# First two experts' rows by TensorE, latents without the wait for cleared rows

**Profiler page.** How to read it: one execution, slowest core, us unless ns; L and a number is a source line. 1 busy time by engine, 2 the same in 40 slices (tenths; PEclk the granted TensorE clock), 3 DMA queues, 4 the chain that set the end, 5 groups by cost and what they waited for, 6 DMA issues and landing times.

```text
span 2521.1 us, 29041 instructions
## 1 busy us (share of the span) xinstructions
PE 2253.5 (89%) x11240; PEld 1803.0 (72%) x11240; DVE 1316.9 (52%) x2235; ACT 1085.8 (43%) x1746; POOL 176.0 (7%) x171
## 2 busy tenths in 40 slices
PE   7899797499894799989899999999998898999999
PEld 4788666355451678778778887877877687788787
DVE  1325354578775463475555553345447555555533
ACT  2424262277664345354443332245447445433322
POOL 2100100211111010210000001012000000000100
PEclk8899899699997899999999999999999999999999
DMA  7327411699996211102223222231110122233221
GB/s 229 126 94 175 105 68 74 271 344 382 380 385 250 69 34 34 67 17 101 67 67 100 93 92 100 100 130 46 63 51 1 67 101 67 67 100 101 100 91 77
DMA packets 137919, 308.23 MB, mean 122 GB/s; under 512 B 16643, under 2 KB 84227, under 8 KB 124815
## 3 DMA queue, kind: packets, MB, share of 16 engines
q1 hardware_dynamic: 118384, 242.32, 26.9%
q0 software_dynamic: 19392, 63.98, 8.4%
HBM read 275.25 MB, written 38.33 MB: 124 GB/s over the span
## 4 chain that ended last, share of the span: by engine, by line
PE 54%; DVE 8%; ACT 4%; issue 2%; DMA 0%; POOL 0%; DVEq 0%; POOLq 0%; ACTq 0%
PE bank L349 15%; PE bank L350 15%; PE bank L351 15%; PE bank L345 6%; PE bank L789 2%; PE bank L558 1%; ACT w_hi L512 1%; DVE w_lo L422 1%; DVE w_lo L519 1%; DVE prob_df L857 0%; ACT w_hi L417 0%; DMA rows<-rows_out,dest 0%; DVE prob_ml L2361 0%; DVE r L2044 0%; DVE o_df L891 0%
## 5 line engine op out<-in xcount | busy, mean ns | idle before, releaser
L422 DVE TENSOR_TENSOR w_lo<-raw,w_hi 128x2048 fp32r<-128x2048 f32 (+1 forms) x107 | 247.3, 2312 | 393.9 <-ACT w_hi L417 393.9
L417 ACT CAST w_hi<-raw 128x2048 fp32r<-128x2048 f32 (+1 forms) x107 | 202.6, 1894 | 406.1 <-PE bank L351 406.1
L349 PE MATMUL bank<-hT_hi,w_hi 128*128 128x512 f32 x888 | 349.2, 393 | 0.0
L350 PE MATMUL bank<-hT_lo,w_hi 128*128 128x512 f32 x888 | 348.0, 392 | 0.0
L351 PE MATMUL bank<-hT_hi,w_lo 128*128 128x512 f32 x888 | 347.6, 391 | 0.0
L349 PE MATMUL bank<-w_hi,hT_hi 128*128 128x512 f32 (+4 forms) x832 | 302.2, 363 | 11.4 <-DVE hT_lo L576 3.9
L351 PE MATMUL bank<-w_hi,hT_lo 128*128 128x512 f32 (+4 forms) x832 | 300.8, 362 | 0.0
L350 PE MATMUL bank<-w_lo,hT_hi 128*128 128x512 f32 (+4 forms) x832 | 300.4, 361 | 0.0
L349 PEld LDWEIGHTS bank<-hT_hi,w_hi 128*128 128x128 f32 x888 | 168.5, 190 | 36.6 <-issue 1.7
L351 PEld LDWEIGHTS bank<-hT_hi,w_lo 128*128 128x128 f32 x888 | 168.3, 189 | 35.6
L350 PEld LDWEIGHTS bank<-hT_lo,w_hi 128*128 128x128 f32 x888 | 168.3, 190 | 34.5
(11 more groups left out here) (596 smaller groups left out, 3774.0 us busy)
## 6 DMA issues: line engine op xcount, KB each, us to landing
gate_up<-in_w_experts SPq DMA_DIRECT2D x64, 1024.0 KB, 25.9
raw<-in_ffn_w_up SPq DMA_DIRECT2D x88, 512.0 KB, 4.4
down<-in_w_experts SPq DMA_DIRECT2D x32, 1024.0 KB, 27.8
raw<-in_ffn_w_down SPq DMA_DIRECT2D x22, 1024.0 KB, 4.7
rows_in<-qB POOLq DMA_DIRECT2D x1, 12032.0 KB, 64.2
raw<-in_ev_w_in SPq DMA_DIRECT2D x10, 1024.0 KB, 4.9
xg<-rows_in POOLq DMA_DIRECT2D x32, 256.0 KB, 8.7
rows_out<-yo POOLq DMA_DIRECT2D x32, 256.0 KB, 6.6
```

The lines of the kernel that those rows point to most:

```text
L349: pe.matmul(dst, w[0], m[0], start=start, stop=False)
L350: pe.matmul(dst, w[0], m[1], start=False, stop=False)
L417: a.copy(h.hi[:, 0:n], raws[i % N_RAW][:, 0:n]).then_inc(*SCALAR.up("w hi", i))
L422: v.tensor_tensor(h.lo[:, 0:n], raws[i % N_RAW][:, 0:n], h.hi[:, 0:n].bitcast(F32), ALU.subtract).then_inc(*VECTOR.up("w lo", i))
```

**Starting point.**

| what | value |
|---|---|
| median of 3 runs | 2522.74 us |
| profiled execution | 2522.87 us |
| its span | 2521.1 us |
| PE busy | 2253.5 us (89%) |
| DVE busy | 1316.9 us (52%) |
| ACT busy | 1085.8 us (43%) |
| POOL busy | 176.0 us (7%) |

**Computes.**

```python
def mla_mixer(h_c, ...):                       # C
    c_q, c_kv, k_rope = jnp.split(h_c, [Q_LORA, Q_LORA + KV_LORA], axis=-1)
    q = (rms_norm(c_q, q_norm_g) @ w_uq).reshape(Bsz, T, C_HEADS, C_NOPE + C_ROPE)
    kv = (rms_norm(c_kv, kv_norm_g) @ w_ukv).reshape(Bsz, T, C_HEADS, C_NOPE + C_V)
    ...
def hierarchical_moe(h, ...):
    ...
    top_val, top_idx = lax.top_k(e_logits, TOP_K)
    ...
    rows = x_pad[row_tok].reshape(n_blocks, ROW_BLK, D)
    def block_ffn(args):
        xb, e = args
        return (jax.nn.silu(xb @ w_gate[e]) * (xb @ w_up[e])) @ w_down[e]
    ys = lax.map(block_ffn, (rows, block_expert)).reshape(P, D) * row_w[:, None]
    out = jnp.zeros((n_tok + 1, D), ys.dtype).at[row_tok].add(ys)[:n_tok]
```

**Patch.** TensorE takes the rows of experts 0 and 1 from `x` itself: VectorE writes `hot_rows`, ones where a token's place (first or second choice) equals one of the 128 rows, and `tensor_first_rows` multiplies `x` with it, which gives the turned rows at once. GpSimd fetches rows only from expert 2 on. The splitting of the first expert's weights moves ahead, between the operations of the route stage. The scatter stays. In stage C the wait for the clearing moves from before the latents to the copies into `qC` and `kC`, whose unused 32 partitions are zeroed by DMA from the cleared `rows_in` instead of by GpSimd's memsets.

```diff
 def gpsimd_b / scalar_b / vector_b: at the end
-            g.wait_ge(*after("cleared"))
-            a.wait_ge(*after("cleared"))
-            v.wait_ge(*after("cleared"))
 def gpsimd_c(g):
             meet(g, "B")
-            g.memset(qC[C_QK:, :, :], 0.0).then_inc(*GPSIMD.up())
-            g.memset(kC[C_QK:, :, :], 0.0).then_inc(*GPSIMD.up("C", "zero"))
+            g.wait_ge(*after("cleared"))
+            spare = P - C_QK
+            for dst in (qC, kC):
+                g.dma_start(dst[C_QK:, :, :].rearrange("p h t -> p (h t)"),
+                            x_dram[0:spare * C_HEADS * T // D, :].rearrange("(p r) d -> p (r d)", p=spare)).then_inc(
+                                *ZERO_IN.up("C", "zero"))
 turned_heads(b) of scalar_c and of vector_c:
+                a.wait_ge(*after("cleared"))
+                v.wait_ge(*after("cleared"))
 def gpsimd_route(g):
             end("O", "pool")
+            end("route", "pool")
...
-            end("route", "pool")
 def scalar_route(a):
             scalar_turn(a, "route", KD, hT)
+            scalar_halves(a, FIRST, 0, (0,))
             a.wait_ge(*after("route", "sum"))
             a.copy(lgT[:, :], banks.of("route")[0:NG + NE, :]).then_inc(*SCALAR.up("lgT"))
+            scalar_halves(a, FIRST, 0, (1,))
 def vector_route(v):
+            for a0 in range(0, AHEAD * ROWS, NE):
+                v.tensor_scalar(places[:, a0:a0 + NE], iota, float(a0), None, ALU.add).then_inc(*VECTOR.up())
+            vector_halves(v, FIRST, 0, (0,))
...
             own(v, VECTOR).tensor_copy(dest[:, :], dest_f[:, :, :].rearrange("p c b -> p (c b)")).then_inc(*VECTOR.up("dest"))
+            for b in range(NB):
+                hot_of = hot_rows[:, b, :]
+                v.tensor_scalar(hot_of, places[:, :], dest_f[:, 0, b:b + 1], None, ALU.is_equal).then_inc(*VECTOR.up())
+                own(v, VECTOR).scalar_tensor_tensor(hot_of, places[:, :], dest_f[:, 1, b:b + 1], hot_of, ALU.is_equal,
+                                                    ALU.add).then_inc(*VECTOR.up("hot rows", b))
+            vector_halves(v, FIRST, 0, (1,))
+        def tensor_first_rows(pe):
+            for half in range(2):
+                bank = take(pe, (FIRST.tag, "rows", half), (FIRST.tag, "xg lo", AHEAD - 1))
+                for k in range(KD // 2):
+                    k0 = half * KD // 2 + k
+                    if half + k == 0:
+                        for b in range(NB):
+                            pe.wait_ge(*after("hot rows", b))
+                    product(pe, bank[:, k * AHEAD * ROWS:(k + 1) * AHEAD * ROWS],
+                            [(x[:, b, k0 * P:(k0 + 1) * P], hot_rows[:, b, :]) for b in range(NB)], FIRST.tag, "rows", half)
 def tensor_experts(pe, z):
-            tensor_xg(pe, z, first)
+            if z is FIRST:
+                tensor_first_rows(pe)
+            else:
+                tensor_xg(pe, z, first)
             tensor_gate_up(pe, z, first)
-            tensor_xg(pe, z, first + 1)
+            if z is not FIRST:
+                tensor_xg(pe, z, first + 1)
+        def scalar_first_rows(a):
+            for half, j, part, k in first_rows_turned():
+                a.wait_ge(*after(FIRST.tag, "rows", half))
+                a.copy(xgT[j][:, k, 0, :], part).then_inc(*SCALAR.up("first hi", half))
+        def vector_first_rows(v):
+            for half, j, part, k in first_rows_turned():
+                v.wait_ge(*after("first hi", half))
+                v.tensor_tensor(xgT[j][:, k, 1, :], part, xgT[j][:, k, 0, :].bitcast(F32),
+                                ALU.subtract).then_inc(*VECTOR.up(FIRST.tag, "xg lo", j))
 scalar_experts (vector_experts likewise), before the loop:
+            if z is FIRST:
+                scalar_halves(a, z, first + 1, (0,))
+                scalar_first_rows(a)
+                scalar_halves(a, z, first + 1, (1,))
+                low_rows(first)
+            else:
...
 def tensor_moe(pe):
-            meet(pe, "route")
 def gpsimd_moe(g):
-            for j in range(N_XG):
+            for j in from_dram(FIRST)[0:N_XG]:
                 gpsimd_rows(g, FIRST, j)
```

More of the change, by code:

```diff
@@ L267, in build @@
         NEAR_IN, T5_IN = ([landing(f"{n}{i}") for i in range(2)] for n in ("near", "t5_"))
-        WR_IN, CLEAR = landing("w_route"), landing("cleared")
+        WR_IN, CLEAR, ZERO_IN = landing("w_route"), landing("cleared"), landing("zero")
         SCATTER = [landing(f"scattered{i}") for i in range(8)]
@@ L1530, in build @@
         NE, NG = N_EXPERTS, N_GROUPS
+        AHEAD = 2
         GU, DOWN = KD * 2 * D_EXPERT, 2 * D
@@ L1569, in build @@
         dest_f = mem.tile("dest_f", [P, 2, NB])
+        places = mem.tile("places", [P, AHEAD * ROWS])
         assert mem.at <= y_at + NB * D * 4
+        hot_rows = region(y_at + N_YO * D * 4 + 2 * D_EXPERT * 4).tile("hot_rows", [P, NB, AHEAD * ROWS])
         iota = con("iota")
@@ L1581, in sync_down, with from_dram @@
             sp.dma_start(down_tiles[j % N_DOWN][:, :], src).then_inc(*z.down[j % N_DOWN].up(z.tag, "down in", j))
+        def from_dram(z):
+            return z.blocks[AHEAD:] if z is FIRST else z.blocks
         def gpsimd_rows(g, z, j):
-            if j - N_XG >= z.blocks[0]:
+            if j - N_XG >= from_dram(z)[0]:
                 g.wait_ge(*after(z.tag, "xg read", j - N_XG))
@@ L1590, in gpsimd_experts @@
             for j in z.blocks:
-                if j + N_XG <= z.blocks[-1]:
+                if j in from_dram(z) and j + N_XG <= z.blocks[-1]:
                     gpsimd_rows(g, z, j + N_XG)
@@ L1812, in tensor_experts, with scalar_halves @@
                 tensor_down(pe, z, j)
-        def scalar_halves(a, z, j):
-            for h in range(2):
+        def scalar_halves(a, z, j, parts=(0, 1)):
+            for h in parts:
                 a.wait_ge(*after(z.tag, "gu in", j, h))
@@ L1820, in scalar_halves, with vector_halves @@
                     *z.S.up(z.tag, "gu hi", j, h))
-        def vector_halves(v, z, j):
-            for h in range(2):
+        def vector_halves(v, z, j, parts=(0, 1)):
+            for h in parts:
                 c = slice(h * GU // 2, (h + 1) * GU // 2)
@@ L1830, in rows_turned, with first_rows_turned @@
             return z.banks.of(z.tag, "xg", j)[:, :].rearrange("p (k r) -> p k r", k=KD)
+        def first_rows_turned():
+            for half in range(2):
+                bank = banks.of(FIRST.tag, "rows", half)[:, :].rearrange("p (k a r) -> p k a r", k=KD // 2, a=AHEAD)
+                for j in range(AHEAD):
+                    yield half, j, bank[:, :, j, :], slice(half * KD // 2, (half + 1) * KD // 2)
+        def scalar_first_rows(a):
[7 more added lines that the diff above has]
+                                ALU.subtract).then_inc(*VECTOR.up(FIRST.tag, "xg lo", j))
         def scalar_experts(a, z):
@@ L1850, in silu @@
                 a.activation(gate_of, gate_of, ACT.Silu).then_inc(*z.S.up(z.tag, "silu", j))
[L1851 to L1855, removed]
+            if z is FIRST:
[4 more added lines that the diff above has]
+            else:
+                scalar_halves(a, z, first)
+                turned(first)
+                scalar_halves(a, z, first + 1)
+                low_rows(first)
+                turned(first + 1)
             silu(first)
@@ L1894, in hidden_rows @@
                 v.tensor_tensor(hid[:, :], gsum[:, 0:D_EXPERT], gsum[:, D_EXPERT:], ALU.mult).then_inc(*z.V.up(z.tag, "hid", j))
[L1895 to L1899, removed]
+            if z is FIRST:
+                vector_halves(v, z, first + 1, (0,))
+                vector_first_rows(v)
+                vector_halves(v, z, first + 1, (1,))
+                sums(first)
+            else:
+                vector_halves(v, z, first)
+                turned(first)
+                vector_halves(v, z, first + 1)
+                sums(first)
+                turned(first + 1)
             hidden_rows(first)
```

**Outcome.** Run time went down by 0.91%.

The changed kernel takes 2499.27 us, the median of 4 runs (2496.55 to 2502.95), beside 2522.34 us for the kernel before in 4 runs. The ratio is 0.9909, with a 95% interval of 0.9898 to 0.9921: 23.0 us less (19.9 to 25.7). The profiled execution took 2497.83 us.

A forecast was written before the change was run, and what follows sets the result against it. The prediction took TensorE to stand still for a DMA in two stretches, with the experts' stretch behind bound by DMA. It summed 2522.7 - 8 (latents) - 12 (experts) = 2503 us, range 2495 to 2512.

The forecast's parts named there:

- The latents: Before stage C's turn: first latent blocks normalized during the projection, only the last block's chain (6 us) left; gain 8 us.
- The zeros by DMA: Stage C: about 1 MB of zeros by DMA after the clearing, needed only at 326.32, so no wait at attention.
- The rival: Stage C: zeros take some 64 us, attention starts 20 us late, about 2523 us; slower given 0.03.
- The first rows: After the destinations: places 2.6 us, 32 picking products 9.7 us (up to 14); first expert at 487, before 495.34.
- The second expert: Behind the first expert: its product no longer waits for its turned rows, another 3 us.
- the 12 us forecast for both experts: Start of the experts' stage: earlier first expert plus 3 us at the second, taken as 12 us.
- The gain holds in a stage bound by DMA because the refill of the weight ring moves too: Experts' stage: refill, at 501.59 before, waits for the first expert's product and moves forward too, so the 12 us should hold.

The follow-up runs named there:

- the latents alone: The kernel before with only the change of stages B and C, first two experts' rows still by DMA: 2513.67 us, ratio 0.9967.
- the rows alone: The changed kernel with stages B and C as before, so stage C waits for the clearing again: 2513.39 us, ratio 0.996.

**Why the prediction was right.**

The main cause of the 23.0 us is two waits of TensorE that hung on DMAs and were shortened: before the latents are turned, 13.87 to 4.31 us, and from the destinations to the first expert's product, 23.52 to 13.52 us. Each part of the change was run alone: the latents alone took 8.3 us off (interval 4.8 to 11.9), the rows alone 10.1 us (6.6 to 13.6). The forecast was 2503 us, within 2495 to 2512; measured were 2499.27 us.

The two waits make 19.6 of the 25.1 us by which the profiled span shrank, where 8 + 12 = 20 were forecast. The other 5.5 us lie elsewhere: 1.9 in the clock of the 24 products from the latents, 0.9 ahead of stage C, 1.6 between the attention of stage C and the destinations, 0.3 in the experts and 0.9 behind them. No run ties them to the change, and one speaks against it: the changed kernel with only the first refill held back has the same code up to the first expert, and there the 24 products took 11.07 us and the first expert's product came 4.8 us later (476.21 instead of 471.41). That the measured time lies 4 us below the forecast is thus not explained by the change.

- **The latents, forecast 8 us.** Right in mechanism, and close in size: 8.3 us alone. The prediction took 6 us for the chain of the last latent block (copy, squares, root, scaling); TensorE's wait for it is 4.3 us, in all four kernels that have this part, so 9.6 us of wait went instead of 8. The trace of the changed kernel shows 12.4 us at the attention, but 0.9 of them were there before stage C and about 2 came from TensorE's clock in that execution. The 24 products behind the turn took 8.83 us there, 10.72 before, 10.80 with the latents' part alone, and again 8.83 with the rows' part alone, behind a wait of 15.61 us.
- **The zeros by DMA, forecast as no wait.** Right. The zeros for the unused partitions of `qC` and `kC` are issued at 281.87 and 282.38 and landed 5.8 us behind; the attention that needs them starts at 313.96. The rival, that they take the clearing's 64 us and stall the attention, did not happen: 1 MB was to be written and not 12.
- **The first rows, forecast 8.3 us of the 12.** The prediction put the first expert's product at 487 instead of 495.3; it came 10.0 us earlier against the destinations. The ones at the places took 2.4 us (forecast 2.6), the 32 products that pick the rows 9.60 us (forecast 9.7), and TensorE waited 1.24 us for the splitting of the result. The fit of the 9.7 is luck: its price of 0.30 us a product came from six records of three products in 0.91 us, and the picking ran at two other prices, one above it and one below. From 460.5 to 464.9 the granted clock was 0.50 and 20 of the 64 records ran, from 466.0 to 470.2 it was 1.00 and 38 ran; by these counts a product of two records cost about 0.44 and 0.22 us. What the picking replaces was a series of DMAs: eight scatters issued from 472.84 to 485.70, 3.69 us until the last had landed, 3.41 us for the fetch (489.40 to 492.81), and 2.53 us of turning and splitting. The Trainium skill, page "DMA: Bandwidth & Descriptors", section "Anatomy of one DMA — SWDGE (gpsimd) path", gives a DMA from GpSimd a fixed part of about 2 us, mostly the wait until the last byte is confirmed; this trace does not contradict it, as both links took longer than that, 3.69 and 3.41 us, but it does not split them into a fixed part and the rest.
- **The second expert, forecast 3 us more.** Right where it was looked for: its product starts 6.46 us behind the first one's instead of 9.56. But it did not last. The first down product then waited 2.34 us and ran at the lower clock, 6.61 us instead of 3.63; TensorE's lead, counted from the destinations, fell from 15.1 us at the first down product to 12.2 at the second. So the 12 us forecast for both experts were 10.1 us when this part was run alone (8.2 by the medians): the first expert gave more than forecast and the second less, and that the two misses nearly cancel is luck.
- **The gain holds in a stage bound by DMA because the refill of the weight ring moves too.** Shown in direction, and less strict than forecast. The refill came 26.3 us earlier, and the last down product 24.2 us earlier, with the DMA share at 1.01 to 1.02. With the first refill held back 14.5 us (and that of the down weights, behind it in the same queue, 3.3 us), and TensorE's start against the destinations untouched, the kernel took 2506.93 us instead of 2499.27, and the stage grew from 285.8 to 294.3 us. So the start of the refill does bear on the end, at about half of what it is moved. Why only half is not shown: refilled at once, the kernel moves 335 GB/s in the 40 us behind, and refilled late 372.
- **What the prediction left out.** TensorE reaches the full clock during the picking products, before the first expert. Before, it idled 22.92 us, and the first products ran at the lower clock. Busy time by stretch, of the kernel before and of the changed one (the seventh column is the granted clock, as a share of the higher of two levels, 2.4 GHz):

```profile
471.80:495.30 23.50, 1.09 (x8) 0.93 (x8) 7.63 (x14) 5.07 (x4) 12.89 (x12) 0.50 0.59 213
495.30:501.50 6.20, 6.16 (x17) 4.62 (x17) 2.67 (x2) 2.92 (x2) 0.00 (x0) 0.60 0.15 42
```

```profile
471.40:475.20 3.80, 3.79 (x17) 3.15 (x18) 0.24 (x1) 1.62 (x1) 0.70 (x2) 1.00 0.61 243
...
483.00:489.70 6.70, 6.62 (x9) 1.75 (x9) 3.99 (x5) 3.92 (x5) 0.00 (x0) 0.54 1.00 382
```

  The first expert's 16 products fill 6.2 us at a mean clock of 0.60 before and 3.8 us at 1.00 after, which is the 2.3 us by which the refill gained on the product. The full clock did not outlast a longer wait: in the changed kernel 1.24 us lie between, and with the splitting of the first weights put back behind the route stage, the same picking products were followed by a wait of 2.46 us, and the first eight products of the expert ran at 0.50 again. The Trainium skill, page "TensorE: Matmul & The Clock Gate", section "What's actually happening", says that the array runs at 1.2 GHz when it has been idle and at 2.4 GHz when it has been busy; this trace agrees, with 0.50 granted in the idle stretch and 1.00 behind the picking products. The last row is the other side of it: the down product behind the 2.34 us wait got 0.54.

Not settled: the two parts alone give 18.4 us (16.2 by the medians) and together 23.0. The intervals can cover the first difference. The traces point to noise, as 5.5 us of the whole change lie outside the two waits, and the stage of the experts differs by up to 5.4 us between executions of kernels whose refill is not held back (283.1 to 288.5 us). But no run here tells a real gain of the combination from noise.

**What to carry to other kernels.**

Where an index is computed on the chip and the first consumer waits for a scatter and a fetch through DRAM, a product with ones at the places can feed that first consumer while the DMAs serve the later ones; price it at both clocks of the trace (here about 0.22 and 0.44 us for 128x128 in float32), and ask at which it will run. In a stage bound by DMA, look for what starts its stream: a gain ahead of the stage lasted in full here when the first refill moved with it, and lost 6.6 of 23.0 us when the refill was held back. A wait for a buffer belongs at the first write into that buffer, not at the start of the stage that holds the write (here 9.6 us of TensorE's time).

**What the runs showed of the hardware.**

The clock behind a wait does not follow from the wait's length alone. The same 24 products took 8.83 us behind waits of 4.31 and 15.61 us (granted clock 1.00), 10.72 and 10.80 us behind waits of 13.87 and 4.30 us (0.82), and 11.07 and 11.03 us behind waits of 4.30 us (0.79 and 0.80) in the kernels with the refill held back and with the splitting put back. And a short wait can be enough: in the kernel with the whole change and in the one with the rows alone, waits of 2.34 and 2.33 us were followed by a down product of 6.61 and 6.59 us, where the kernel before needed 3.63 us without a wait. In the kernel with the splitting put back behind the route stage, a wait of 2.46 us behind 9.99 us of picking products was followed by eight products at a granted clock of 0.50.
